# The FFN's gate and up by seven half-size block products in place of eight, with the weight sums on GpSimd from the third block on

### What does this kernel compute?

```python
h = h + (mg[:, :, 0] * a + mg[:, :, 1] * s) @ lw['w_o']
f = rmsnorm(h, lw['ffn_norm'])
h = h + (jax.nn.silu(f @ lw['w_ffn_gate']) * (f @ lw['w_ffn_up'])) @ lw['w_ffn_down']
g = jax.nn.sigmoid(rmsnorm(h, lw['ple_norm']) @ lw['w_ple_gate'])
return h + g * (p_l @ lw['w_ple'])
```

### What was edited?

The gate block (rows of W_gate for 128 outputs) and the up block above one another, cut at the middle of k, are a 2 x 2 matrix A (A11, A12 gate; A21, A22 up), and the activations, cut at the middle of k and of the tokens, a 2 x 2 matrix B. The change forms A x B by Winograd's seven products. Sums of activations (X1 to X4) are formed once, by VectorE, while `wo` runs; four sums of weights (S1 to S4) for each block, by VectorE for the first two blocks and by GpSimd from the third; ScalarE makes the high parts of seven half slabs and VectorE the low parts. ScalarE keeps three partial sums of PSUM, VectorE adds them to the other banks. Gate and up have slabs of their own, three sets of 4096 columns in place of ring slots. `up` is no longer multiplied by `rs`: down's result is.

```diff
-    for c in range(FC):
-        for kind in ("gate", "up"):
-            group((kind, c), plain_steps(slab(kind, c), KC))
-            if (kind, c) == ("gate", 0):
-                group(("norm", 1), None)
...
+PARTS = ["A11", "S1", "S2", "A12", "S3", "A22", "S4"]
+PART_AT = {"A11": 0, "A12": 512, "A21": 1024, "A22": 1536, "S1": 2048, "S2": 2560, "S3": 3072, "S4": 3584}
+PART_OF = {1: "A11", 2: "A12", 3: "S4", 4: "A22", 5: "S1", 6: "S2", 7: "S3"}
...
+def products():
+    out = [(1, 0)]
+    for c in range(FC):
+        out += [(5, c), (6, c), (2, c), (7, c)] + [(1, c + 1)] * (c + 1 < FC) + [(4, c), (3, c)]
...
+        w_set = [ar(10880, 4096)] + [ring_flat[:, 4096 * s:4096 * s + 4096] for s in range(2)]
...
+        bank_a = [2 * p0, 2 * ((p0 + 2) % 4)]
+        bank_c = [2 * p0 + 1, 2 * ((p0 + 2) % 4) + 1]
+        bank_d = [2 * ((p0 + 1) % 4), 2 * ((p0 + 3) % 4)]
...
+            def load_gate(c):
+                eng.dma_start(w_set[0 if c == 0 else 1 + (c - 1) % 2][:, 0:SLAB].rearrange("p (k n) -> p k n", k=KC),
+                              gate_w[:, :, P * c:P * c + P]).then_inc(gate_in[c % 2], 16)
+            def load_up(c):
+                eng.dma_start(w_set[0 if c == 0 else 1 + (c - 1) % 2][:, SLAB:2 * SLAB].rearrange("p (k n) -> p k n", k=KC),
+                              up_w[:, :, P * c:P * c + P]).then_inc(up_in[c % 2], 16)
...
+            for c in range(3, FC):
+                eng.wait_ge(*product_done(2, c - 2))
+                load_gate(c)
+                eng.wait_ge(*product_done(4, c - 2))
+                load_up(c)
...
+            def weight_sum(c, q):
+                x, y, op = {1: ("A21", "A22", ALU.add), 2: ("S1", "A11", ALU.subtract), 3: ("A11", "A21", ALU.subtract), 4: ("A12", "S2", ALU.subtract)}[q]
+                if q == 1:
+                    eng.wait_ge(*w_in_at(gate_in, c))
+                    eng.wait_ge(*w_in_at(up_in, c))
+                    if c >= 3:
+                        eng.wait_ge(*product_done(3, c - 2))
+                if q in (2, 4):
+                    eng.wait_ge(*past("weights_summed", 4 * c + q // 2))
+                eng.tensor_tensor(w_half(c, f"S{q}", w_set), w_half(c, x, w_set), w_half(c, y, w_set), op).then_inc(S["weights_summed"], 1)
...
+                    eng.wait_ge(*past("weights_summed", 8))
+                    for c in range(2, FC):
+                        for q in range(1, 5):
+                            weight_sum(c, q)
...
+                eng.wait_ge(*product_done(6 if c < 4 else 7 if c < 8 else 4 if c < 12 else 3, FC - 1))
                 eng.activation(mid_hi[c], mid[:, c, :], ACT.Copy).then_inc(S["mid_high"], 1)
...
+            def half_high(c, part):
+                if part[0] == "S":
+                    eng.wait_ge(*past("weights_summed", 4 * c + int(part[1])))
+                else:
+                    eng.wait_ge(*w_in_at(up_in if part == "A22" else gate_in, c))
+                n = half_count(c, part) - 11
+                if n >= 0:
+                    old = {v: i for i, v in PART_OF.items()}[PARTS[n % 7]]
+                    eng.wait_ge(*product_done(old, n // 7))
+                eng.activation(w_half_hi(c, part), w_half(c, part, w_set), ACT.Copy).then_inc(S["half_high"], 1)
+            def keep(c, which, i, b):
+                eng.wait_ge(*product_done(i, c))
+                if c:
+                    eng.wait_ge(*past("c_made", (3 * c - 2, 3 * c, 3 * c - 1)[which]))
+                eng.activation(kept[which], bank(b)[:, 0:HT], ACT.Copy).then_inc(S["part_kept"], 1)
+            def silu(c):
+                eng.wait_ge(*past("gate_scaled", c + 1))
+                eng.activation(sil[:, c % 2, :], sil[:, c % 2, :], ACT.Silu).then_inc(S["silu_done"], 1)
...
+                for part in {3: ("A11", "S1"), 4: ("S2", "A12"), 5: ("S3", "A22"), 6: ("S4",)}.get(k, ()):
+                    half_high(0, part)
+                if k == 6:
+                    half_high(1, "A11")
+            keep(0, 0, 1, bank_a[0])
+            eng.wait_ge(*done(("wo", KC - 1)))
...
             for c in range(FC):
-                name = ("gate", c)
-                eng.wait_ge(*out_of(name))
-                eng.activation(sil[:, c % 2, :], sil[:, c % 2, :], ACT.Silu).then_inc(S["silu_done"], 1)
+                s, more = c % 2, c + 1 < FC
+                if c and more:
+                    half_high(c + 1, "A11")
                 if c:
-                    mid_part(c - 1)
-                    high_after(("up", c - 1))
-                high_after(name)
-            mid_part(FC - 1)
-            high_after(("up", FC - 1))
+                    silu(c - 1)
+                keep(c, 1, 6, bank_a[s])
+                if more:
+                    for part in ("S1", "S2", "A12", "S3"):
+                        half_high(c + 1, part)
+                else:
+                    for m in range(4):
+                        mid_part(m)
+                keep(c, 2, 7, bank_a[s])
+                if more:
+                    half_high(c + 1, "A22")
+                    half_high(c + 1, "S4")
+                    keep(c + 1, 0, 1, bank_a[1 - s])
+                else:
+                    for m in range(4, 12):
+                        mid_part(m)
+                if c == 0:
+                    for h in range(2):
+                        eng.wait_ge(*past("norm_sum", 1))
+                        ins = eng.activation(rt[:, h * HT:(h + 1) * HT], bank(norm_banks[h])[:, 0:HT], ACT.Sqrt, bias=eps_t[:, :], scale=1.0 / D)
+                    ins.then_inc(S["root_done"], 1)
+            first = split_index[step_slab("wo", KC - 1)] + 1
+            eng.wait_ge(*product_done(3, FC - 2))
+            weights_high(first)
+            silu(FC - 1)
+            for m in range(12, 16):
+                mid_part(m)
+            weights_high(first + 1)
+            for m in range(16, FC):
+                mid_part(m)
+            weights_high(first + 2)
 
...
+            def t_parts(k):
+                n1, n2 = slice(0, HT), slice(HT, TT)
+                eng.tensor_scalar(uT[:, k, :], hT[:, k, :], vec[:, 8 + k:9 + k], None, ALU.mult).then_inc(S["u_new"], 1)
+                eng.wait_ge(S["u_new"], KC + k + 1)
+                if k < 4:
+                    tt(X1[:, k, :], uT[:, k, n2], uT[:, k, n1], ALU.subtract).then_inc(S["t_new"], 1)
+                    return
+                j, made = k - 4, 4 + 3 * (k - 4)
+                tt(X3[:, j, :], uT[:, k, n2], uT[:, j, n2], ALU.subtract).then_inc(S["t_new"], 1)
+                tt(X2[:, j, :], uT[:, k, n2], X1[:, j, :], ALU.subtract).then_inc(S["t_new"], 1)
+                eng.wait_ge(*past("t_new", made + 2))
+                eng.wait_ge(*past("t_high", j + 1))
+                tt(uT_r[:, j, n2], X1[:, j, :], f32(u_hi[:, j, n2]), ALU.subtract).then_inc(S["t_split"], 1)
+                eng.wait_ge(*past("t_split", max(1, 2 * j)))
+                tt(X4[:, j, :], uT[:, k, n1], X2[:, j, :], ALU.subtract).then_inc(S["t_new"], 1)
...
+            def weight_sum(c, q):
+                x, y, op = {1: ("A21", "A22", ALU.add), 2: ("S1", "A11", ALU.subtract), 3: ("A11", "A21", ALU.subtract), 4: ("A12", "S2", ALU.subtract)}[q]
+                if q == 1:
+                    eng.wait_ge(*w_in_at(gate_in, c))
+                    eng.wait_ge(*w_in_at(up_in, c))
+                if q in (2, 4):
+                    eng.wait_ge(*past("weights_summed", 4 * c + q // 2))
+                tt(w_half(c, f"S{q}", w_set), w_half(c, x, w_set), w_half(c, y, w_set), op).then_inc(S["weights_summed"], 1)
+            def half_low(c, part):
+                eng.wait_ge(*past("half_high", half_count(c, part)))
+                if part == "A11":
+                    if c < 2:
+                        eng.wait_ge(*past("weights_summed", 4 * c + 3))
+                    elif c >= 3:
+                        eng.wait_ge(*product_done(1, c - 1))
+                    else:
+                        eng.wait_ge(*past("norm_sum", 1))
+                else:
+                    eng.wait_ge(*past("weights_summed", 4 * c + (4 if part in ("S2", "A12", "S4") else 3)))
+                tt(w_half_lo(c, part), w_half(c, part, w_set), f32(w_half_hi(c, part)), ALU.subtract).then_inc(S["half_split"], 1)
+            def c11(c):
+                eng.wait_ge(*past("part_kept", 3 * c + 1))
+                eng.wait_ge(*product_done(2, c))
+                if c == 0:
+                    eng.wait_ge(S["sq_added"], KC - 1)
+                if c >= 2:
+                    eng.wait_ge(S["mid_new"], c - 1)
+                tt(sil[:, c % 2, 0:HT], bank(bank_d[c % 2])[:, 0:HT], kept[0], ALU.add).then_inc(S["c_made"], 1)
+            def c22(c):
+                eng.wait_ge(*past("part_kept", 3 * c + 3))
+                eng.wait_ge(*product_done(5, c))
+                tt(mid[:, c, HT:TT], bank(bank_c[c % 2])[:, 0:HT], kept[2], ALU.add).then_inc(S["c_made"], 1)
+            def c12(c):
+                eng.wait_ge(*product_done(3, c))
```

(229 more changed lines are left out.)

26 lines of the change are left out of this document (15 added, 11 removed).

### What does the profiler show before the change?

One profiled execution on the slowest core, in us unless ns is written; L12 is line 12 of the kernel. 1 busy time (PEld: TensorE's weight loads), 2 busy tenths in 40 slices (PEclk: granted clock), 3 DMA queues, 4 the chain that ended last, 5 costly groups with the idle time before them and its releaser, 6 DMA issues.

```text
span 1113.2 us, 20077 instructions
## 1 busy us (share of the span) xinstructions
PE 1066.8 (96%) x8625; PEld 1015.8 (91%) x8625; DVE 471.7 (42%) x975; ACT 405.5 (36%) x702; POOL 345.9 (31%) x169
## 2 busy tenths in 40 slices
PE   5999999999999999988999999999999999999996
PEld 4899999998999966656899999999999999999995
DVE  4996886104432247753673243322322320110544
ACT  5456322344222267855323332222223222222313
POOL 2542322331000010021435524334334444544320
PEclk9899999998999999999999999999999999999998
DMA  9543273867238015156623322332323322332402
GB/s 234 125 107 97 77 231 89 255 189 238 87 72 103 1 44 221 49 167 215 195 79 93 89 83 80 92 94 78 95 80 92 90 78 81 93 93 82 132 20 81
DMA packets 164707, 125.23 MB, mean 112 GB/s; under 512 B 21195, under 2 KB 153771, under 8 KB 162828
## 3 DMA queue, kind: packets, MB, share of 16 engines
q1 hardware_dynamic: 160696, 106.92, 35.0%
q0 software_dynamic: 3456, 16.78, 4.4%
q10 hardware_dynamic: 468, 0.27, 0.1%
HBM read 110.18 MB, written 15.69 MB: 113 GB/s over the span
## 4 chain that ended last, share of the span: by engine, by line
PE 84%; DVE 4%; ACT 3%; issue 3%; POOL 2%; DMA 2%; SPq 1%; ACTq 1%; DVEq 0%; POOLq 0%
PE pair L1810 20%; PE pair L1812 20%; PE pair L1811 19%; PE pair L1992 3%; PE pair L1993 3%; PE pair L1994 3%; PE pair L1817 3%; PE pair L2138 2%; POOL ring_r L743 2%; PE pair L2115 1%; PE pair L2125 1%; DMA ring<-in_w_in 1%; PE pair L1987 1%; DVE arena L1240 1%; SPq L611 1%
## 5 line engine op out<-in xcount | busy, mean ns | idle before, releaser
L743 POOL TENSOR_TENSOR ring_r<-ring,ring_r 128x1024 fp32r<-128x1024 f32 (+2 forms) x123 | 293.5, 2395 | 491.5 <-ACT ring_r L852 489.0
L1811 PE MATMUL pair<-uT_r,ring_r 128*128 128x272 f32 (+1 forms) x1328 | 383.9, 289 | 0.0
L1810 PE MATMUL pair<-arena_r,ring_r 128*128 128x272 f32 (+1 forms) x1008 | 297.0, 295 | 5.4 <-DVE uT_r L1240 3.3
L1812 PE MATMUL pair<-arena_r,ring_r 128*128 128x272 f32 (+1 forms) x1008 | 294.0, 292 | 0.0
L1810 PE MATMUL pair<-zT_r,ring_r 128*128 128x272 f32 x928 | 270.5, 292 | 0.0
L1812 PE MATMUL pair<-zT_r,ring_r 128*128 128x272 f32 x928 | 268.5, 289 | 0.0
L1811 PEld LDWEIGHTS pair<-uT_r,ring_r 128*128 128x128 f32 (+1 forms) x1328 | 250.8, 189 | 0.7
L1810 PEld LDWEIGHTS pair<-arena_r,ring_r 128*128 128x128 f32 (+1 forms) x1008 | 190.8, 189 | 7.8 <-DVE uT_r L1240 4.2
L1812 PEld LDWEIGHTS pair<-arena_r,ring_r 128*128 128x128 f32 (+1 forms) x1008 | 190.7, 189 | 0.4
L1810 PEld LDWEIGHTS pair<-zT_r,ring_r 128*128 128x128 f32 x928 | 174.7, 188 | 0.4
L1812 PEld LDWEIGHTS pair<-zT_r,ring_r 128*128 128x128 f32 x928 | 174.6, 188 | 0.0
(11 more groups left out here) (332 smaller groups left out, 1377.8 us busy)
## 6 DMA issues: line engine op xcount, KB each, us to landing
ring<-in_w_in SPq DMA_DIRECT2D x26, 512.0 KB, 4.2
ring<-in_w_ffn_gate SPq DMA_DIRECT2D x22, 512.0 KB, 3.8
ring<-in_w_ffn_up SPq DMA_DIRECT2D x22, 512.0 KB, 3.8
ring<-in_w_ffn_down SPq DMA_DIRECT2D x16, 512.0 KB, 4.0
gate_spill<-arena SPq DMA_DIRECT2D x16, 272.0 KB, 5.1
ring<-in_w_o SPq DMA_DIRECT2D x8, 512.0 KB, 4.0
ring<-in_w_ple_gate SPq DMA_DIRECT2D x8, 512.0 KB, 4.0
arena<-gate_spill SPq DMA_DIRECT2D x2, 1904.0 KB, 13.2
```

The costliest lines, as they stand in the source:

```text
L743: eng.tensor_tensor(ring_r[:, n % RING, 0:slab_size(n)], ring[:, n % RING, 0:slab_size(n)], hi, ALU.subtract).then_inc(S["slab_split"], 1)
L1810: eng.matmul(out, w_hi, x_hi(k)[:, cols], start=n == 0, stop=False)
L1811: eng.matmul(out, w_hi, x_lo(k)[:, cols], start=False, stop=False)
L1812: ins = eng.matmul(out, w_lo, x_hi(k)[:, cols], start=False, stop=n == len(steps) - 1)
```

### How long did it take before?

| what | value |
|---|---|
| time, median of 3 runs | 1114.2 us (1109.92 to 1116.05) |
| the profiled execution's own time | 1115.03 us |
| its span in the profile | 1113.2 us, 20077 instructions |
| granted TensorE clock, mean | 0.983 of full speed |
| busy: TensorE, VectorE, ScalarE, GpSimd | 1066.8, 471.7, 405.5, 345.9 us |
| gate and up on VectorE, start of the first eviction to end of the last multiply | 643.8 to 902.1 us |

### What was expected?

TensorE was taken to bound the FFN's gate and up: 33 us saved, less 4 (loop), 8 (start), 4.5 (end) and 1 (after down), leaves 15 us: 1099 us, between 1085 and 1117.

### Faster or slower?

Run time went down by 0.66%.

The kernel with the change takes 1104.77 us (median of 8 runs, 1101.73 to 1110.72) against 1112.68 us before (8 runs): a ratio of 0.9934, 95% interval 0.9909 to 0.9958. The profiled execution's own time is 1105.43 us, its span 1103.6 us.

A forecast was written before the change was run, and what follows sets the result against it.

The forecast's parts named there:

- The gain: FFN gate and up: 84 matmuls in place of 96 in each of 22 blocks, 10.59 us for 12.10, 33 us in all.
- The loop, 4 us: Steady blocks: the way from up's load to product 4 takes about 10.8 us a block, 4 us lost over 19 blocks.
- the chain's rows: Loop: load 3.8 us, three weight sums of 1.2, half a high copy, half a keeping, product 4 (1.5): 9.8 us.
- an allowance of 1.0 us for handovers: Loop: added to the 9.8 us from load to product 4, giving about 10.8 us a block.
- The start, 8 us: Stage's start: product 5 needs late sums; block 1's reciprocal (3.55 us) delays the keeping for product 7; 8 us lost.
- The end, 4.5 us: Before down: first slab's high copy and split stand behind four ScalarE copies; TensorE idles 4.5 us beyond product 3.
- 1 for a VectorE operation after down: After down: one more VectorE operation costs 1 us.
- The other side: Blocks: VectorE and GpSimd keep each other waiting until a block takes 12.3 us; with both ends 1132 us; chance slower 0.17.

### Why the prediction's direction and range held, and its gain was nearly twice the measured one

Forecast were 1099 us, 15 us less, in a range of 1085 to 1117; measured were 1104.77 us, 7.9 us less (9.7 in the two traces, from the first output chunk to the first down chunk). **The main cause:** 84 matmuls in place of 96 a block are worth 33.3 us, and 23.5 of them are given back, half of it (11.8 us) at the start, where VectorE is busy from the output projection's last chunks until block 1.

**The step that failed:** the forecast had 17.5 us given back (8 at the start, 4 in the loop, 4.5 at the end, 1 behind down), and its terms for the two ends priced TensorE's waits alone. The three long waits took 12.5 us (3.3 and 4.3 at the start, 4.9 at the end), as much as the 8 and 4.5 set down for them. But 4.4 us of slow matmuls came behind them, for which the sum had no term, and 2.2 us of the two ends are left for shorter waits. That the time fell into the range says little: 1117 us lies above the time before.

*The gain.* That TensorE bounds the stage and that 12 matmuls of 0.126 us fall away in each of 22 blocks held: with both waits of the loop taken away the blocks came 10.56 us apart, against 12.10 before.

*The loop, 4 us: right in size, half right in its reason.* It gave back 4.4 us, at 10.84 us a block. The prediction led it through up's load, three weight sums, S3's high copy and the keeping of product 7 to product 4 (a block's products run 5, 6, 2, 7, 4, 3, with the next block's 1 ahead of 4). In the trace product 3 mostly waits instead: VectorE's sum for it ended at 698.52 and product 3's first matmul came at 698.57, after the one before at 698.26. That sum stood behind two low parts that had waited for GpSimd. Putting that sum forward alone changed nothing (10.86 us); with the keeping (ScalarE's copy of a product's bank) moved ahead of S3's copy too, the blocks took 10.56 us and the kernel 1097.86 us, a ratio to before of 0.9879. Two chains of nearly the same length close this loop, and the prediction named one. That 4 came so near 4.4 is in part luck: the chain's rows added up to 9.8 us, less than the matmuls' 10.59, and an allowance of 1.0 us for handovers set the size.

*The start, 8 us: mis-sized; it was 11.8.* The prediction priced a chain: activation sums for product 5, and a reciprocal ahead of the first silu, which stands ahead of the keeping that product 7 needs. The waits ahead of these two products were there, 3.3 and 4.3 us; the slow matmuls behind them (2.85 us) and shorter waits (about 1.3) made the rest. Behind both waits stands VectorE: it was busy 17.6 of the 18 us from 614 to 632 and 27.5 of the 28 from there to 660 (5.4 and 12.9 us before), with low parts, activation sums and weight sums that used to be none of its work there. Three low parts (2 us) moved behind the last output chunk's sums cut the wait ahead of product 5 from 3.3 to 1.5 us, but product 6 then waited 1.8 us, and block 3 began 93.95 us after the first output chunk in place of 93.94: that order was worth nothing. Taking time from VectorE was worth it: a multiply in place of the reciprocal, 2.8 us less, let block 3 begin 3.6 us sooner (one run), and four low parts that no longer ran beside GpSimd's sums (2.49 us in place of 5.40) 2.2 us sooner. Both of these also shorten what stands ahead of the first silu, so they fit the prediction's chain as well. And one order stays untested: the reciprocal began 3.6 us after the root that it needs was ready, behind those low parts. So it is not shown that VectorE's work as a whole, whatever its order, sets the wait ahead of product 7. VectorE's waits for GpSimd were named in the prediction as a way to the slower side, but no term of the sum held them. The Trainium skill's page "SBUF — State Buffer", section "Who interferes with whom", says that a VectorE instruction with two SBUF inputs and a GpSimd instruction that reads SBUF shut each other out; the 5.40 and 2.49 us agree.

*What had no term at all: slow matmuls.* After standing 3.3, 4.3 and 4.9 us TensorE came back at a granted clock of 0.50, the lower of its two levels (1.2 GHz), and for 12 to 14 matmuls took 0.227 us each (the first 0.39) in place of 0.126: 1.3 to 1.6 us on top of each wait, 4.4 in all, 2.85 of them at the start and 1.55 at the end. Where the wait ahead of product 7 was cut to 0.5 or 0.7 us, by the multiply in place of the reciprocal or by holding GpSimd's sums back, no such stretch followed it. The Trainium skill's page "TensorE: Matmul & The Clock Gate", section "HAM oscillation — how this bites in real kernels", tells of waits inside a kernel that bring the lower clock back; the granted clock of 0.50 agrees.

*The end, 4.5 us and 1 for a VectorE operation after down: 7.3 and nothing.* The wait was forecast with its cause, the first down slab's high copy and split behind ScalarE's copies, and was 4.9 us; the slow matmuls (1.55 us) and a wait of 0.5 us for ScalarE's keeping made most of the rest. But the forecast cause is only where the wait fell. With that copy put forward the wait ahead of down vanished and a longer one rose at the second slab, whose 2.4 us split took 7.88 us while VectorE ran nine low parts in a row: 1109.72 us, 5 us worse than the change. With VectorE made to wait for that split as well, it took 2.35 us, and the end was as long as in the kernel after (28.6 and 28.5 us). Both orders tried ended no sooner. That the sum of low parts and splits, 22 low parts once spread over 22 blocks and now at their end, sets the 28.5 us fits this, but no run took that work away, so what sets the length of the end stays open. Down's chunks come 16.65 us apart before and after, so the added operation cost nothing.

*The other side.* That VectorE and GpSimd keep each other waiting until a block takes 12.3 us did not come: their waits cost the steady blocks 0.25 us each.

### What carries over to other kernels?

When TensorE is given less to do, add up what every other engine must do in the same stretch, above all where the steady loop begins and ends and its work lies in a heap: here less work on an engine that was busy throughout brought the next block forward, and the other orders tried at the two ends did not. Price each wait of TensorE of several microseconds with the slow matmuls behind it. Where two chains of like length close a loop, taking one wait away shows nothing; look at what waits next, and take both away before the loop is called bound by the engine.

### What did the runs show of the hardware?

A GpSimd instruction that falls into a run of VectorE instructions can wait until the run is over, not only until the one that is under way: 7.88 us for a split that took 2.35 us with VectorE held back, and that ended 2.2 us after the run did. In the other direction VectorE's four low parts took 5.40 us beside GpSimd's sums and 2.49 alone.

How long TensorE stays at the lower clock differed: behind the same wait of 3.3 us ahead of product 5, 12 matmuls ran slow in the kernel after, and 35 to 37 in four of the others (12, a short wait, then 23 to 25), which put block 0's first sum 0.8 to 0.9 us later in those.
